# Seven block products in place of eight in the gate and up projections of a SwiGLU FFN, fp32 split matmuls, one core

## The edit

The diff, cut to its core:

```diff
 # TensorE
+            def product(slot, c0, i, b, first):
+                out = bank[b][:, 0:HALF]
+                for c in range(4):
+                    hi, lo = w_hi[slot][:, c0 + c, :], w_lo[slot][:, c0 + c, :]
+                    pe.matmul(out, hi, t_hi[i][:, c, :], start=first and c == 0, stop=False, skip_group_check=True)
+                    pe.matmul(out, hi, t_lo[i][:, c, :], start=False, stop=False, skip_group_check=True)
+                    mm = pe.matmul(out, lo, t_hi[i][:, c, :], start=False, stop=(c == 3), skip_group_check=True)
+                return mm
...
+                        pe.wait_ge(b_ready, n + 1)
+                        pe.wait_ge(p1_out, n + 1)
+                        product(1, 4, T_2, z, False).then_inc(p6_mm, 1)
...
+                            pe.wait_ge(c12_done, n)
+                        product(1, 0, T_1, BW, True).then_inc(p5_mm, 1)
...
+                        pe.wait_ge(c_ready, n + 1)
+                        pe.wait_ge(u2_out, n + 1)
+                        product(3, 0, T_3, z, False).then_inc(p7_mm, 1)
+                        if c < last:
+                            one(n + 1)
+                        pe.wait_ge(d_ready, n + 1)
+                        pe.wait_ge(u3_out, n + 1)
+                        product(2, 4 * (n % 2), T_4, z, False).then_inc(p4_mm, 1)
+                        pe.wait_ge(c22_done, n + 1)
+                        product(3, 4, B22, BW, False).then_inc(p3_mm, 1)
+                        if c < last:
+                            two(n + 1)
 # SyncE
+                            sp.wait_ge(s_step, 4 * (n0 + c) + 4)
                             for k in range(2):
-                                load_next(unit(l, f, p, 2 * PORT[p]) + 2 * i + k + LEAD, k)
+                                load_main(unit(l, f, p, 2 * c + 2 + k))
 # VectorE, start of an FFN (norm_apply_t)
+                scaled(range(0, 8))
+                lo(B11, n11)
+                scaled(range(8, 12))
+                lo(B21, n21)
...
+                tsum(0, n11, n12, n11)
+                scaled(range(12, 16))
...
+                tsum(1, t_two[:], n22, n11)
+                tsum(2, n12, n22, n12)
+                lo(T_2, t_two[:])
+                lo(T_1, n11)
+                tsum(3, n21, n21, t_two[:])
+                lo(T_3, n12)
+                lo(T_4, n21)
+                lo(B22, n22)
```

More of the change, by code:

```diff
@@ L47 @@
 NPB = 5
+B11, B21, T_2, T_1, T_3, T_4, B22 = range(7)
+BZ, BW, BY = (0, 1), 2, 3
 AG = 32
@@ L452, in norm_samples @@
                                    ALU.add).then_inc(us_step, 1)
-            for k in range(LEAD):
-                low(k, k)
             for l in range(DEPTH):
-                for n, (first, count) in enumerate(((0, FFN_U), (FFN_U, MIX_U), (FFN_U + MIX_U, FFN_U))):
+                for n, (first, count) in enumerate(((0, 28), (28, 28), (56, 24))):
                     def wait_x():
@@ L521, in ffn @@
             def ffn(l, f):
                 for p in range(3):
[L523 to L536, removed]
+                    n0, w0, last = pair(l, f, p, 0), whole(l, f, p, 0), PORT[p] - 1
@@ new lines, in ffn, with tokens, one, two @@
+                    n0, w0, last = pair(l, f, p, 0), whole(l, f, p, 0), PORT[p] - 1
+                    def tokens(i):
+                        if p == 0 and c == 0:
+                            pe.wait_ge(t_ready, 7 * gi + i + 1)
+                    def one(n):
+                        pe.wait_ge(a_ready, n + 1)
+                        if n >= 2:
+                            pe.wait_ge(hf0_done, n - 1)
+                        product(0, 0, B11, BZ[n % 2], True).then_inc(p1_mm, 1)
+                    def two(n):
+                        if n >= 1:
+                            pe.wait_ge(c11_done, n)
+                        product(0, 4, B21, BY, True).then_inc(p2_mm, 1)
@@ L939, in ffn @@
                             dst = bank[4 + s] if m % 2 == 0 else bank[2 + s]
                             for c in range(PORT[p]):
-                                if m == 0 and c in (0, PORT[p] - 1):
-                                    cc = PORT[p] - 2 if c == 0 else PORT[p] - 1
-                                    pe.wait_ge(h_ready, half_pair(l, f, p, cc, s) + 3)
-                                mm = mm3(dst[:, 0:HALF], slot, c, h_hi[:, c, cols[s]], h_lo[:, c, cols[s]],
-                                         c == 0, c == PORT[p] - 1)
+                                if m == 0 and c in (0, last):
+                                    pe.wait_ge((h0_ready, h1_ready)[s], n + (c == last))
@@ L947, in ffn @@
+                                mm = mm3(dst[:, 0:HALF], (w0 + m) % 4, c, h_hi[:, c, cols[s]], h_lo[:, c, cols[s]],
+                                         c == 0, c == last)
                             mm.then_inc(wslot_free if s else out_done, 1)
@@ L1450, in add_last_square, with lo_a, lo_b, lo_c @@
                     .then_inc(acc_done, 1)
+            def lo_a(n):
+                dve.wait_ge(hia_done, n + 1)
+                dve.tensor_tensor(w_lo[0][:], raw[0][:].rearrange("p (c m) -> p c m", m=P), w_hi[0][:].bitcast(F32),
+                                  ALU.subtract).then_inc(a_ready, 1)
+            def lo_b(n):
+                dve.wait_ge(hib_done, n + 1)
+                dve.tensor_tensor(w_lo[1][:], s_t[:], w_hi[1][:].bitcast(F32), ALU.subtract).then_inc(b_ready, 1)
+            def lo_c(n):
+                dve.wait_ge(hic_done, n + 1)
+                dve.tensor_tensor(w_lo[3][:], s_t[:], w_hi[3][:].bitcast(F32), ALU.subtract).then_inc(c_ready, 1)
@@ new lines, in s_late, with first_lo @@
+            def s_late(n):
+                g, v = (raw[i][:].rearrange("p (c m) -> p c m", m=P) for i in range(2))
+                dve.wait_ge(b_ready, n + 1)
+                dve.wait_ge(d_ready, n + 1)
+                dve.tensor_tensor(s_t[:, 0:4, :], g[:, 0:4, :], v[:, 0:4, :], ALU.subtract).then_inc(s_step, 1)
+                dve.tensor_tensor(s_t[:, 4:8, :], g[:, 4:8, :], s_t[:, 4:8, :], ALU.subtract).then_inc(s_step, 1)
+            def first_lo(k, n, at):
+                if k == 0:
+                    lo_a(n)
+                    s_in_pair(n, at)
+                elif k == 1:
+                    lo_b(n)
+                elif k == 2:
+                    lo_d(n)
+                    s_late(n)
+                else:
+                    lo_c(n)
```

481 lines of the change are left out of this document (333 added, 148 removed).

## The program it belongs to

```
def swiglu(x, w_in, w_out):
    a, b = jnp.split(x @ w_in, 2, axis=-1)
    return (jax.nn.silu(a) * b) @ w_out

x = x + 0.5 * (1.0 + g1) * swiglu(modulate(x, ln_g, sh1, sc1), w_ffn1_in, w_ffn1_out)
```

## Baseline

| | us |
|---|---|
| median of 3 runs (2923.28 to 2931.95) | 2926.59 |
| the profiled execution, its own time | 2926.51 |
| its span, first to last instruction | 2924.7 |
| PE busy in it | 2752.1 (94%) |
| DVE / ACT / POOL busy | 1142.5 / 732.4 / 888.9 |

### Its profile

How to read it: one execution, slowest core, us unless ns; L and a number is a source line. 1 busy time by engine, 2 the same in 40 slices (tenths; PEclk the granted TensorE clock), 3 DMA queues, 4 the chain that set the end, 5 groups by cost and what they waited for, 6 DMA issues and landing times. The chain is left out here.

```text
span 2924.7 us, 46226 instructions
## 1 busy us (share of the span) xinstructions
PE 2752.1 (94%) x18292; PEld 2567.2 (88%) x18292; DVE 1142.5 (39%) x2042; ACT 732.4 (25%) x1216; POOL 888.9 (30%) x362
## 2 busy tenths in 40 slices
PE   6899999989789899999989999998997998999997
PEld 2699999989676899999979999998986788999997
DVE  2532332353675353232353223236257435323234
ACT  1211111232344221121141111113334433111112
POOL 0233233333110233333342333334321023333333
PEclk9999999989899999999999999998998998999998
DMA  9533323222240112222224242332214111222213
GB/s 382 190 119 106 121 101 130 102 76 70 78 144 10 51 65 74 71 72 79 79 102 145 79 149 100 109 110 84 80 51 147 45 40 48 79 80 72 80 65 108
DMA packets 81989, 284.51 MB, mean 97 GB/s; under 512 B 10080, under 2 KB 13056, under 8 KB 81216
## 3 DMA queue, kind: packets, MB, share of 16 engines
q1 hardware_dynamic: 71424, 259.35, 25.5%
q10 hardware_dynamic: 10432, 23.27, 2.6%
HBM read 276.13 MB, written 6.46 MB: 97 GB/s over the span
## 5 line engine op out<-in xcount | busy, mean ns | idle before, releaser
L434 POOL TENSOR_TENSOR w_lo<-raw,w_hi 128x1024 fp32r<-128x1024 f32 x340 | 848.9, 2509 | 2020.3 <-ACT w_hi L475 2020.3
L860 PE MATMUL bank<-n_hi,w_hi 128*128 128x320 f32 x3264 | 1027.1, 315 | 58.3 <-DVE n_lo L1401 58.3
L861 PE MATMUL bank<-n_lo,w_hi 128*128 128x320 f32 x3264 | 1017.6, 312 | 0.0
L862 PE MATMUL bank<-n_hi,w_lo 128*128 128x320 f32 x3264 | 1017.4, 312 | 0.0
L860 PEld LDWEIGHTS bank<-n_hi,w_hi 128*128 128x128 f32 x3264 | 620.5, 190 | 103.0 <-issue 67.3
L861 PEld LDWEIGHTS bank<-n_lo,w_hi 128*128 128x128 f32 x3264 | 621.4, 190 | 0.1
L862 PEld LDWEIGHTS bank<-n_hi,w_lo 128*128 128x128 f32 x3264 | 620.8, 190 | 0.0
L475 ACT CAST w_hi<-raw 128x1024 fp32r<-128x1024 f32 x340 | 345.9, 1046 | 631.2 <-PE bank L862 514.4
L860 PE MATMUL bank<-h_hi,w_hi 128*128 128x320 f32 x1408 | 435.8, 310 | 0.0
L862 PE MATMUL bank<-h_hi,w_lo 128*128 128x320 f32 x1408 | 435.3, 309 | 0.0
L861 PE MATMUL bank<-h_lo,w_hi 128*128 128x320 f32 x1408 | 435.3, 309 | 0.0
(11 more groups left out here) (223 smaller groups left out, 2349.3 us busy)
## 6 DMA issues: line engine op xcount, KB each, us to landing
raw<-in_wmain SPq DMA_DIRECT2D x340, 512.0 KB, 3.2
araw<-in_wada SPq DMA_DIRECT2D x144, 512.0 KB, 6.7
pk_t<-in_pastkT ACTq DMA_DIRECT2D x16, 256.0 KB, 3.8
pv<-in_pastv ACTq DMA_DIRECT2D x16, 256.0 KB, 4.4
x<-in_xT SPq DMA_DIRECT2D x1, 2560.0 KB, 16.0
y<-y_sb SPq DMA_DIRECT2D x1, 2560.0 KB, 7.5
s_s<-in_s ACTq DMA_DIRECT2D x4, 512.0 KB, 3.8
uk_t<-in_ukT ACTq DMA_DIRECT2D x2, 1024.0 KB, 6.4
```

What stands on the lines that cost most here:

```text
L434: pool.tensor_tensor(w_lo[slot][:], raw[slot % 2][:].rearrange("p (c m) -> p c m", m=P), w_hi[slot][:].bitcast(F32), ALU.subtract).then_in ...
L860: pe.matmul(out, w_hi[w][:, c, :], r_hi, start=first, stop=False)
L861: pe.matmul(out, w_hi[w][:, c, :], r_lo, start=False, stop=False)
L862: return pe.matmul(out, w_lo[w][:, c, :], r_hi, start=False, stop=last)
```

## Expected

TensorE's matmul spacing bounds gate/up stretches, the norm's chain and clock the FFN starts. From 2926.5 us, -82.4 (other stretches), +11.7 (starts) and +2 (prologue) give 2857.8, stated as 2857 us; range 2834 to 2905.

## On the chip

New time over old: 0.9748, so faster.

The changed kernel takes **2852.3 us** (median of 4 runs, 2847.45 to 2853.77) against 2924.9 in the same comparison: a ratio of 0.9748, 95% interval 0.9736 to 0.9760. Forecast was 2857, so the time is inside the range and within 0.2% of the likeliest case. But three terms of the sum were off, by 8, 12 and 7 us and not all in one direction, so that it came so close is in part luck; the experiments are about these terms.

A forecast was written before the change was run, and what follows sets the result against it.

The forecast's parts named there:

- Spacing of matmuls bounds a pair: Gate/up stretches: only TensorE's matmul spacing, 0.1467 us, sets the time; seven products of a pair take 12.32 us.
- Chain from p3 to p7, wait 0.17: Handover from one pair's p3 to the next pair's p7: 5.46 us against TensorE's 5.28, so 12.49 a pair without ada.
- The longer chain: Rival, pairs without ada: waits between engines lengthen the path from p3 to 13.3 us a pair; 2892 us, chance 0.15.
- Raw-load loop 11.7 us and hidden: Weight loading through SP: 8.3 us plus 3.4 to landing of the gate unit, hidden behind the pair.
- that rival: Loading two units together is slow: 14.8 us a pair, 142 us more, 3000 us in all; chance 0.07.
- Other stretches -82.4: The eight gate/up stretches that follow an output stretch: 41.2 us less a layer, 82.4 in two layers.
- Four starts +11.7: First blocks of an FFN: 4.2, 3.1, 2.3 and 2.1 us more, with late p6 and half clock for 10.3 us.
- the rival on the clock: FFN starts: TensorE's clock recovers, three products take 1.76 instead of 3.2 us, each start 4.6 shorter; 2838 us, chance 0.13.
- the term of 2.8 for waits and drain: FFN starts without ada: 2.8 us added for waits and draining the pipe, within the 132.5 us block.
- Prologue +2, up to 9: DVE prepares the first pair's weights, 9 us, before ada goes on; eight ada buffers bridge most: +2, between 0 and 9.
- Loops written out, 0: Gate/up code without loops: back branches already cost nothing in the looped stretch, so the term is 0.
- Output stretches, 0: Output stretches stay as they are; the next pair's first weights, made in their last four units, are covered.

The follow-up runs named there:

- the chain opened: Changed kernel with ACT's copy of p1+p6 put ahead of the silu of the first tokens in every pair: 2847.1 us, ratio 0.9722.

## Review

### Why the prediction was right, and where it was not

- *Spacing of matmuls bounds a pair: right.* 84 x 0.1467 = 12.32; measured 12.40, and 12.32 with the chain opened.
- *Chain from p3 to p7, wait 0.17: right, mis-sized.* The wait is 0.08, and the path at its end another one (rounding of the next gate unit) that happens to be as long. The longer chain (13.3 a pair) did not come.
- *Raw-load loop 11.7 us and hidden: right, with 0.6 us to spare*, close to 12.4 less 11.7. The price of that rival was too low: it left out the clock.
- *Other stretches -82.4: measured -88.9.* The terms for draining and waits were too large by about 0.8 a stretch. The end of each stretch still costs: p4 of the last pair waits 0.77 us for the copy before it, as there is no p1 of a next pair between.
- *Four starts +11.7: measured 0.0*, the step that failed most. p6 at X + 30.3 was right (30.1 to 30.7), and so was its cause. But the half clock was taken for 10.3 us from p6 on, as in the example; it lasted 3 to 5.6, so one to two products were slow and not three, and the ada work fell into the fast part. The granted clock had fallen to 0.50 already 6 to 8 us ahead of p6, while TensorE was waiting. So the rival on the clock held in part. The starts without ada came out 2.3 and 4.1 us shorter than forecast: an estimate from the rows gives 1.5 and 2.5 of it to the clock and 1.1 and 1.4 to the term of 2.8 for waits and drain, which measured 1.7 and 1.4; p6 came 0.4 later in the one and 0.2 earlier in the other.
- *Prologue +2, up to 9: measured +9.7.* The step "eight buffers bridge most of it" failed. The loads of all eight had been issued when DVE turned away, two had landed, and the last of them landed 8 us into the 15.0 in which no other could be issued; then the transfers stood still.
- *Loops written out, 0:* not tried by itself. In the straight code's pairs without ada no two matmuls start more than 0.23 us apart, but for that wait of p4 in a stretch's last pair.
- *Output stretches, 0:* +4.6, of which 1.3 and 1.2 in the last one of either layer. The trace shows the cause there: the last pair's `h_lo` takes 2.66 us beside a `low` of POOL for an output unit, and TensorE waits for it. The prediction had 0.4 us for this.

```profile
1420.26 2.40 POOL L459 TENSOR_TENSOR w_lo<-raw,w_hi 128x1024 fp32r<-128x1024 f32 x1 [2.86 <-ACT w_hi L499]
1420.35 2.66 DVE L1742 TENSOR_TENSOR h_lo<-g,h_hi 128x320 fp32r<-128x320 f32 x1
1423.06 0.41 PE L993 MATMUL bank<-h_hi,w_hi 128*128 128x320 f32 x1 [0.96 <-DVE h_lo L1742]
```

- *The sum:* its terms were off by +7.7, -11.7, -6.5, +4.6 and -4.4 us. They cancel in part: the sum is 10 us from the profiles' difference, and the forecast 5 from the median. The mechanism of the pairs was right; that the whole came so close is partly luck.

### What to carry to other kernels

Removing an eighth of the matmuls gave half of it: most of the other half stayed at the four starts, where the operands are prepared, mostly on DVE, and in a prologue that was bound by transfers. Ask of a buffer ring how long no buffer will be released, and how long the loads already issued will last: 15.0 us against 8 stopped the transfers here, 3.9 against 9 did not. And look at the order on the engine that hands over results: one copy of 0.42 us behind seven roundings, in four places, cost 10 us together.

### What was not expected of the hardware

- An idle time of TensorE can cost more than its length: after 3.1 us of waiting in each pair, with the loads later, the clock was at 0.50 for about 10 matmuls, 1.4 us more. It need not: with p1's copy earlier, the clock stayed at 1.00 through a wait of 2.86 us ahead of p7 and behind it, in the window below; in two of that run's four starts it fell to 0.50 there, for 3.4 and 6.8 us.

```profile
1029.90:1036.60 6.70, 3.83 (x26) 3.60 (x25) 5.77 (x9) 3.63 (x7) 0.00 (x0) 1.00 0.00 0
```

- POOL's operations over SBUF hold DVE's by turns: moving POOL's start by 1.1 us moved the victims (0.49 to 1.83 us for a sum, or 1.21 to 2.74 and 0.19 to 2.33 for the next two) and gained nothing. The Trainium skill ("SBUF — State Buffer", SBUF: two separate sides) has the port that both share as an exclusive lock; these rows agree.
